# Expert choice by rank, and VectorE's routing work in another order, in a decoder layer with 16 experts

### What does this kernel compute?

```python
def hier_moe(x, w_group, b_group, w_expert, b_expert, w_gate, w_up, w_down):
    xt = x.reshape(B_ * S, D)                                     # 512 tokens x 1024
    g_prob = softmax(xt @ w_group + b_group)                      # 4 groups
    g_w, g_idx = top_k(g_prob, 1)
    e_logits = (xt @ w_expert + b_expert)[of group g_idx]         # 4 experts a group
    e_w, e_idx = top_k(softmax(e_logits), 2)
    e_w = e_w / sum(e_w)
    gid = g_idx * EXPERTS_PER_GROUP + e_idx
    w_tok = g_w * e_w
    combine = one_hot(gid) weighted by w_tok
    for e in range(16):
        h = silu(xt @ w_gate[e]) * (xt @ w_up[e])                 # 1024 -> 512
        y = y + combine[:, e] * (h @ w_down[e])                   # 512 -> 1024
    return y
```

### What was edited?

VectorE finds the choice by rank. For each set of four logits one subtraction of all pairs (4 x 4), one comparison with a constant (0 or the smallest normal number, so that a tie goes to the lower index) and one sum give each logit's rank; the first two tiles' ranks are taken ahead of the last tile's residual, the others behind its logits. Group is rank 0, experts are ranks below 2. The softmax weights and the record addresses, which stood between the copies of the first two `first` columns and `elo(0, 0)`, become two functions that are called after `elo(3, 0)`: `softmax_parts` ahead of `xt_lo(1, 1)` and `records` behind `slots_of(2, EARLY, 6)`. `elo(1, 0)` moves up behind `elo(0, 0)`. ScalarE's exponential moves behind `xt_hi(1, 1)`. TensorE does unit 0 as four high x high products, then four high x low, then four low x high, each pass with its own wait, and the counts of `keep_warm` change. The part of GpSimd is not changed.

```diff
-            keep_warm(32, 4)
+            keep_warm(29, 4)
             pe.wait_ge(s_pool, 4)
             pe.wait_ge(s_mask, 1)
...
             last.then_inc(s_pos, 1)
+            keep_warm(9, 1)
             pe.wait_ge(s_rec, 1)
...
-            keep_warm(24, 1)
+            keep_warm(30, 1)
             pe.wait_ge(s_xg[0], 16)
...
             pe.wait_ge(s_x1tsb, T + 2)
-            pe.wait_ge(s_lo, MIX_UNITS + 1)
...
-            for k in range(4):
-                xs, ws = block(k)
-                high(bank(2), e_hi[:, 0, xs], w_hi[:, 0, ws], w_lo[:, 0, ws], k == 0)
-            pe.wait_ge(s_xtlofirst, 1)
-            for k in range(4):
-                xs, ws = block(k)
-                last = pe.matmul(bank(2), e_lo[:, 0, xs], w_hi[:, 0, ws], start=False, stop=False, skip_group_check=True)
+            pe.wait_ge(s_hi, MIX_UNITS + 1)
+            passes = [(e_hi, w_hi), (e_hi, w_lo), (e_lo, w_hi)]
+            for n, (x, w) in enumerate(passes):
+                if n == 1:
+                    pe.wait_ge(s_lo, MIX_UNITS + 1)
+                elif n == 2:
+                    pe.wait_ge(s_xtlofirst, 1)
+                for k in range(4):
+                    last = pe.matmul(bank(2), x[:, 0, k * P:(k + 1) * P], w[:, 0, k * DE:(k + 1) * DE], start=(n == 0 and k == 0), stop=False,
+                                     skip_group_check=True)
...
             for v0 in range(3):
                 ehi(v0, 0)
-            act.wait_ge(s_rneed, 1)
-            act.activation(r_x, r_x, ACT.Exp).then_inc(s_rexp, 1)
...
             xt_hi(1, 1)
+            act.wait_ge(s_rneed, 1)
+            act.activation(r_x, r_x, ACT.Exp).then_inc(s_rexp, 1)
             silu(0, 2, 0)
...
+            def ranks(t0):
+
+                ls = r_l[:, t0:t0 + 2, :].rearrange("p t (g e) -> p (t g) e", e=4)
+                shape = (P, 2 * (1 + NG), 4, 4)
+                link(dve.tensor_tensor(r_beats, ls.rearrange("p s (a i) -> p s a i", a=1).broadcast_to(shape),
+                                       ls.rearrange("p s (j a) -> p s j a", a=1).broadcast_to(shape), ALU.subtract))
+                tie = cst[:, C_TIE:C_TIE + 16].rearrange("p (a j i) -> p a j i", a=1, j=4)
+                link(dve.tensor_tensor(r_beats, r_beats, tie.broadcast_to(shape), ALU.is_ge))
+                link(dve.tensor_reduce(r_rank[:, t0:t0 + 2, :].rearrange("p t (g e a) -> p (t g) e a", e=4, a=1), r_beats, AX.X, ALU.add))
+
+            ranks(0)
             residual(T - 1, 1)
...
             link(logits_of(T - 1))
-            first_max(r_l, r_hot, r_top, r_first, T * (1 + NG))
-            link(dve.scalar_tensor_tensor(out=r_l2, in0=r_hot[:, :, NG:NL], scalar=-BIG, in1=r_l[:, :, NG:NL], op0=ALU.mult, op1=ALU.add))
-            first_max(r_l2, r_hot2, r_top2, r_first2, T * NG)
-            group = r_hot[:, :, 0:NG]
+            ranks(T // 2)
+            link(dve.tensor_scalar(r_group, r_rank[:, :, 0:NG], 0.5, None, ALU.is_lt))
...
-            link(dve.tensor_tensor(r_both, r_hot[:, :, NG:NL], r_hot2, ALU.add))
-            in_group(r_msk, r_both).then_inc(s_mask, 1)
+            dve.scalar_tensor_tensor(out=four(r_msk), in0=four(r_rank[:, :, NG:NL]), scalar=1.5, in1=group_four,
+                                     op0=ALU.is_lt, op1=ALU.mult).then_inc(s_mask, 1)
...
             slots_of(0, 1, 5)
             slots_of(1, 2, 3)
-            (17 instructions: softmax parts, exponential's input, addresses, weights, s_addr to 2)
             elo(0, 0)
+            elo(1, 0)
+
+            def softmax_parts():
...
+            def records():
...
+                dve.tensor_copy(addr_i[:, :, :].rearrange("p k i -> p (k i)"), r_adr.rearrange("p n a -> p (n a)")).then_inc(s_addr, 1)
+                dve.wait_ge(s_rexp, 1)
...
+                dve.tensor_tensor(weight_of(rec_i[:, :, 1, 2:3]), weight_of(rec_i[:, :, 0, 2:3]), r_x[:, :, NG:NG + 1], ALU.mult).then_inc(s_addr, 1)
...
-            elo(1, 0)
             elo(2, 0)
             place(2)
             place(3)
             elo(3, 0)
+            softmax_parts()
             xt_lo(1, 1)
             slots_of(2, EARLY, 6)
+            records()
             elo(4, 0)
```

More of the change, by code:

```diff
@@ L66 @@
 C_SCAN = C_MASK + 64 * (1 + len(LEVELS))
-C_W4 = C_SCAN + SEQ
-C_E16 = C_W4 + 4
+C_TIE = C_SCAN + SEQ
+C_E16 = C_TIE + 16
 C_REC = C_E16 + NE
@@ L87, in shape_constants @@
     c[:, C_SCAN:C_SCAN + SEQ] = (np.arange(SEQ) % CH != 0)[None]
-    c[:, C_W4:C_W4 + 4] = [4, 3, 2, 1]
+    c[:, C_TIE:C_TIE + 16] = [0 if i < j else np.finfo(np.float32).tiny for j in range(4) for i in range(4)]
     c[:, C_E16:C_E16 + NE] = np.arange(NE)
@@ L297, in build @@
         r_msk = msk_b[:, :].rearrange("p (i e) -> p i e", i=T)
-        r_l, r_hot, r_top, r_first = rcol(T, NL), rcol(T, NL), rcol(T * (1 + NG), 1), rcol(T * (1 + NG), 1)
-        r_l2, r_hot2, r_top2, r_first2 = rcol(T, NE), rcol(T, NE), rcol(T * NG, 1), rcol(T * NG, 1)
-        r_x, r_d, r_both, r_gsum, r_gw, r_q = rcol(T, NG + 1), rcol(T, NG), rcol(T, NE), rcol(T, 1), rcol(T, 1), rcol(T, 1)
+        r_l, r_group, r_hot, r_hot2, r_top = rcol(T, NL), rcol(T, NG), rcol(T, NE), rcol(T, NE), rcol(T, 1)
+        r_rank, r_beats, r_step = rcol(T, NL), rcol(2 * (1 + NG), 4, 4), rcol(T, NE)
+        r_x, r_gsum, r_gw, r_q = rcol(T, NG + 1), rcol(T, 1), rcol(T, 1), rcol(T, 1)
         r_sel, r_pos, r_t16, r_at1, r_adr, r_cnt = rcol(2, T, NE), rcol(T, NE), rcol(2 * T, NE), rcol(T, NE), rcol(2 * T, 1), rcol(1)
@@ L1120, in _ @@
             pe.wait_ge(s_x1tsb, T + 2)
-            pe.wait_ge(s_lo, MIX_UNITS + 1)
-            block = lambda k: (slice(k * P, (k + 1) * P), slice(k * DE, (k + 1) * DE))
-            for k in range(4):
-                xs, ws = block(k)
-                high(bank(2), e_hi[:, 0, xs], w_hi[:, 0, ws], w_lo[:, 0, ws], k == 0)
-            pe.wait_ge(s_xtlofirst, 1)
-            for k in range(4):
-                xs, ws = block(k)
-                last = pe.matmul(bank(2), e_lo[:, 0, xs], w_hi[:, 0, ws], start=False, stop=False, skip_group_check=True)
+            pe.wait_ge(s_hi, MIX_UNITS + 1)
[8 more added lines that the diff above has]
+                                     skip_group_check=True)
             last.then_inc(s_used, 1)
@@ L1860, in _ @@
             link(logits_of(T - 1))
[L1861 to L1870, removed]
-            first_max(r_l, r_hot, r_top, r_first, T * (1 + NG))
-            link(dve.scalar_tensor_tensor(out=r_l2, in0=r_hot[:, :, NG:NL], scalar=-BIG, in1=r_l[:, :, NG:NL], op0=ALU.mult, op1=ALU.add))
-            first_max(r_l2, r_hot2, r_top2, r_first2, T * NG)
-            group = r_hot[:, :, 0:NG]
+            ranks(T // 2)
+            link(dve.tensor_scalar(r_group, r_rank[:, :, 0:NG], 0.5, None, ALU.is_lt))
+            four = lambda v: v.rearrange("p t (g e) -> p t g e", g=NG)
+            group_four = r_group.rearrange("p t (g a) -> p t g a", a=1).broadcast_to((P, T, NG, EPG))
             def in_group(dst, src):
-                four = lambda v: v.rearrange("p t (g e) -> p t g e", g=NG)
-                return dve.tensor_tensor(four(dst), four(src), group.rearrange("p t (g a) -> p t g a", a=1).broadcast_to((P, T, NG, EPG)), ALU.mult)
-            link(dve.tensor_tensor(r_both, r_hot[:, :, NG:NL], r_hot2, ALU.add))
-            in_group(r_msk, r_both).then_inc(s_mask, 1)
+                return dve.tensor_tensor(four(dst), four(src), group_four, ALU.mult)
+            dve.scalar_tensor_tensor(out=four(r_msk), in0=four(r_rank[:, :, NG:NL]), scalar=1.5, in1=group_four,
+                                     op0=ALU.is_lt, op1=ALU.mult).then_inc(s_mask, 1)
             dve.wait_ge(s_used, MIX_UNITS)
@@ L1906, in _ @@
             slots_of(1, 2, 3)
[L1907 to L1924, removed]
@@ L1925, in _ @@
-            elo(0, 0)
+            elo(0, 0)
+            elo(1, 0)
+            def softmax_parts():
+                link(dve.tensor_reduce(r_top, r_l[:, :, 0:NG], AX.X, ALU.max))
+                link(dve.tensor_scalar(r_hot, r_rank[:, :, NG:NL], 0.5, None, ALU.is_lt))
+                link(dve.tensor_scalar(r_hot2, r_rank[:, :, NG:NL], 1.0, None, ALU.is_equal))
+                link(dve.tensor_tensor(r_x[:, :, 0:NG], r_l[:, :, 0:NG], bc(r_top, NG), ALU.subtract))
+                in_group(r_sel[:, 0], r_hot)
+                link(in_group(r_sel[:, 1], r_hot2))
+                link(dve.tensor_tensor(r_step, r_sel[:, 1], r_sel[:, 0], ALU.subtract))
+                link(dve.tensor_tensor(r_step, r_step, r_l[:, :, NG:NL], ALU.mult))
+                dve.tensor_reduce(r_x[:, :, NG:NG + 1], r_step, AX.X, ALU.add).then_inc(s_rneed, 1)
@@ new lines, in records @@
+            def records():
+                link(dve.scalar_tensor_tensor(out=r_pos, in0=pos, scalar=float(NE), in1=e16.broadcast_to((P, T, NE)), op0=ALU.mult, op1=ALU.add))
+                r_sel_flat, r_t16_four = r_sel, r_t16.rearrange("p (k i) e -> p k i e", k=2)
```

(9 more changed lines are left out.)

### What did one profiled run look like?

How to read it: one execution, slowest core, us unless ns; L and a number is a source line. 1 busy time by engine, 2 the same in 40 slices (tenths; PEclk the granted TensorE clock), 3 DMA queues, 4 the chain that set the end, 5 groups by cost and what they waited for, 6 DMA issues and landing times.

```text
span 614.9 us, 9763 instructions
## 1 busy us (share of the span) xinstructions
PE 593.7 (97%) x3691; PEld 478.3 (78%) x3691; DVE 478.1 (78%) x572; ACT 373.9 (61%) x401; POOL 128.2 (21%) x111
## 2 busy tenths in 40 slices
PE   8999999999999999999799999999999999999991
PEld 7878888788888678877688888888888888888880
DVE  3758598794577775446898889888888988888967
ACT  3659434431215984213478877877877777787745
POOL 0004222290000441000484532111110111111010
PEclk9999999999999999999899999999999999999996
DMA  8831233223306002975699999999999999999754
GB/s 325 298 96 60 62 131 114 90 72 78 72 1 205 2 3 102 422 278 225 211 388 419 419 373 366 391 388 394 412 399 390 389 390 388 399 411 395 267 172 136
DMA packets 42573, 155.77 MB, mean 253 GB/s; under 512 B 11955, under 2 KB 12163, under 8 KB 30252
## 3 DMA queue, kind: packets, MB, share of 16 engines
q1 hardware_dynamic: 37516, 138.40, 57.7%
q0 software_dynamic: 5024, 16.92, 10.6%
HBM read 139.96 MB, written 15.34 MB: 253 GB/s over the span
## 4 chain that ended last, share of the span: by engine, by line
PE 92%; DVE 4%; ACT 1%; issue 1%; DMA 1%; DVEq 0%; SPq 0%
PE psum L663 26%; PE psum L665 25%; PE psum L664 25%; PE psum L1063 2%; PE psum L781 2%; PE psum L921 2%; PE psum L898 2%; PE psum L1080 1%; PE psum L885 1%; PE psum L677 1%; DMA cst<-in_c_main 1%; ACT ring L1338 1%; PE psum L823 1%; PE psum L811 1%; PE psum L767 1%
## 5 line engine op out<-in xcount | busy, mean ns | idle before, releaser
L1801 DVE TENSOR_TENSOR w_lo<-ring,w_hi 128x2048 fp32r<-128x2048 f32 x95 | 216.4, 2294 | 23.7 <-ACT w_hi L1371 23.6
L663 PE MATMUL psum<-w_hi,act_hi 128*128 128x512 f32 x538 | 216.5, 402 | 0.8 <-DVE w_lo L1801 0.6
L665 PE MATMUL psum<-w_hi,act_lo 128*128 128x512 f32 x538 | 210.2, 391 | 0.0
L664 PE MATMUL psum<-w_lo,act_hi 128*128 128x512 f32 x538 | 209.9, 390 | 0.0
L1371 ACT ACTIVATE w_hi<-ring 128x2048 fp32r<-128x2048 f32 x96 | 182.1, 1916 | 25.0 <-PE psum L665 22.4
L663 PEld LDWEIGHTS psum<-w_hi,act_hi 128*128 128x128 f32 x538 | 101.2, 188 | 27.0 <-DVE w_lo L1801 4.7
L665 PEld LDWEIGHTS psum<-w_hi,act_lo 128*128 128x128 f32 x538 | 101.0, 188 | 21.8
L664 PEld LDWEIGHTS psum<-w_lo,act_hi 128*128 128x128 f32 x538 | 101.2, 188 | 19.1
L617 POOL DMA_INDIRECT acc_dram<-misc,slots x15 | 25.4, 1693 | 193.7 <-ACT misc L1421 175.9
L1219 ACT ACTIVATE w_hi<-ring 128x2048 fp32r<-128x2048 f32 x17 | 32.6, 1918 | 49.2 <-PE psum L665 47.4
L1530 DVE TENSOR_TENSOR w_lo<-ring,w_hi 128x2048 fp32r<-128x2048 f32 x17 | 39.8, 2344 | 22.3 <-ACT w_hi L1219 22.1
(11 more groups left out here) (254 smaller groups left out, 697.0 us busy)
## 6 DMA issues: line engine op xcount, KB each, us to landing
ring<-in_w_gate SPq DMA_DIRECT2D x32, 1024.0 KB, 17.3
ring<-in_w_up SPq DMA_DIRECT2D x32, 1024.0 KB, 19.1
ring<-in_w_down SPq DMA_DIRECT2D x32, 1024.0 KB, 19.6
ring<-in_w_in SPq DMA_DIRECT2D x13, 1024.0 KB, 6.2
ring<-in_w_o SPq DMA_DIRECT2D x4, 1024.0 KB, 4.8
acc_dram<-ring SPq DMA_DIRECT2D x5, 512.0 KB, 4.0
ring<-in_x SPq DMA_DIRECT2D x2, 1024.0 KB, 6.5
ring<-strip_dram SPq DMA_DIRECT2D x8, 256.0 KB, 4.7
```

The source lines that it names most:

```text
L663: pe.matmul(dst, lh, rh, start=first, stop=False, skip_group_check=True)
L664: pe.matmul(dst, lh, rl, start=False, stop=False, skip_group_check=True)
L665: return pe.matmul(dst, ll, rh, start=False, stop=last, skip_group_check=True)
L1801: dve.tensor_tensor(w_lo[:, v0 % WBUF, :], ring[:, slot, :], w_hi[:, v0 % WBUF, :].bitcast(F32), ALU.subtract).then_inc(s_lo, 1)
```

### What were the times without the change?

| what | value |
|---|---|
| time, median of 3 runs | 617.22 us (616.98 to 617.65) |
| the profiled execution's own time; its span | 616.78 us; 614.9 us |
| busy share of the span: TensorE, VectorE, ScalarE, GpSimd | 97%, 78%, 61%, 21% |
| chain that ended last, share of TensorE | 92% |
| TensorE's granted clock, 292 to 296 us | 1.00 |
| the same, 299 to 300 us and 300 to 301 us | 0.50 and 0.50 |
| the same, 302 to 303 us | 1.00 |
| TensorE busy, 321 to 330 us and 330 to 348 us | 9.00 of 9.00 us and 18.00 of 18.00 us |
| VectorE busy in the same two stretches | 8.04 and 16.07 us |
| DMA share in the same two stretches | 1.01 and 1.02 |
| TensorE's waits, 286 to 375 us, longest | 1.6 us for the chosen mask, 1.2 us for the one-hot rows, 0.7 and 0.4 us for ScalarE |

### Did it help?

Slower: a run takes 2.0% more time than it did.

| | before | after |
|---|---|---|
| median of 4 runs | 617.1 us (616.85 to 617.65) | 629.75 us (628.03 to 631.73) |
| ratio | | 1.020, 95% interval 1.0182 to 1.0217 |
| profiled execution: time, span | 616.78 us, 614.9 us | 628.03 us, 626.2 us |
| TensorE busy, share of span | 593.7 us, 97% | 595.2 us, 95% |
| chain that ended last: TensorE, DMA, GpSimd | 92%, 1%, not shown | 87%, 3%, 2% |

The account below looks back on a forecast made before the run. The prediction took the end to be set by VectorE's serial choice, then by TensorE, busy without gaps from 321 us. It summed 617.2 + 8.5 (wait) + 1.3 (clock) = 627 us, range 622 to 631 us.

Parts of the forecast that it names:

- The chosen mask: On VectorE, a choice of five instead of thirteen dependent instructions brings the mask, first gather and first expert 1.9 us earlier.
- Without the third gather's delay: The shorter choice on VectorE, with unit 1's low part earlier, would alone be worth 0.5 to 2 us.
- The earlier low part of unit 1: Saves TensorE's 0.6 us wait, but VectorE's moved work before unit 4's low part eats most of that.
- The third gather: On GpSimd, issued at 328 to 329 us instead of 315.58 us, landing at about 339 us, perhaps a little earlier.
- The scatters: GpSimd's five before the third gather take 12 to 14 us: 2.5 us each where DMA is fuller, 0.3 us between.
- 8.5 us of delay: The sum's term for TensorE's wait for the third gather, wanted at 329.67 us and landing about 9 us later.
- 1 to 1.5 us were forecast for the clock: Behind TensorE's wait, the clock at 0.50 for some 3 us costs 1 to 1.5 us more.
- The sum: Whole kernel: 617.2 + 8.5 + 1.3 = 627 us, range 622 to 631 us; slower was given 0.91.
- Both terms: The two additions to 617.2 us: 8.5 us for TensorE's wait and 1.3 us for the slow clock behind it.
- The later gathers: Gathers after the third keep their slack, since all moves; no further loss was added for them.

### Why was the prediction right, and where its terms were off?

The kernel took 629.75 us where 627 us (622 to 631) had been forecast; before it took 617.1 us. The main cause is the one forecast: the change moves the last token weight 13 us later on VectorE, GpSimd needs it for its first record scatter and issues the third gather only behind five scatters, and TensorE then waits 10.05 us for the third expert's tokens, in a stretch where it had been busy without a gap. Three runs show it, beside which the kernel before took 617.77 us. With the move alone made in the old kernel it took 631.99 us. With the changed kernel and only the third and fourth gather put ahead of the scatters it took 619.01 us, without that wait. With the third gather behind two scatters instead of five the wait was 1.79 us and the one execution took 621.4 us.

Step by step:

- The chosen mask was forecast 1.9 us earlier: right. The choice went from 3.39 to 1.51 us, and the first expert's transposes from 302.67 to 300.74 us.
- Without the third gather's delay the change was forecast to gain 0.5 to 2 us: right, near the lower end. TensorE reached the transposes of the first expert's hidden values 0.83 us earlier than before and was 0.70 us ahead when the wait for the third gather began. With VectorE's old order put back and the rest of the change kept, the kernel took 616.44 us against 617.77 us, 1.3 us less.
- The earlier low part of unit 1 was forecast to save 0.6 us, of which the moved work eats most: too mild. By the second transposes TensorE was 2.80 us ahead (307.73 for 310.53 us), and at unit 4 it waited 1.65 us for a low part that stood behind the moved work on VectorE, so that at the first expert's transposes of the hidden values it was 0.83 us ahead (320.03 for 320.86 us). That is 1.97 us given back, more than the 0.87 us that TensorE had gained between the first and the second transposes.
- The third gather was forecast to be issued at 328 to 329 us and to land at 339 us: issued at 329.02 us, landed at 338.98 us. The issue is 13.4 us later than before, and GpSimd's five scatters, which start 0.9 us behind the weight, run from 315.34 to 328.71 us right ahead of it.
- The scatters were forecast at 2.5 us each because DMA is fuller there: the duration was about right, the reason wrong. Scatters took 0.97 to 0.98 us with DMA at a share of 1.01 to 1.02, while VectorE stood idle, and 2.02 to 3.07 us at a share of 1.01 to 1.03 while it was subtracting; see the last section.
- 8.5 us of delay were forecast from the wait: 9.35 us at the third transposes (339.02 for 329.67 us), the wait of 10.05 us less the 0.70 us by which TensorE was ahead. The forecast had named about 9 us and allowed for a somewhat earlier landing because the weight ring is full; the DMA share stayed at 0.95 or more until 339 us, and the gather landed no earlier.
- 1 to 1.5 us were forecast for the clock: 1.55 us, by the distance of two fixed points in TensorE's order, 10.82 us against 9.27 us. With the move alone made in the old kernel a wait of 10.06 us was followed by 2.31 us of such loss, so this term varies.
- The sum: 9.35 + 1.55 = 10.9 us where 9.8 us had been added up. The profiled executions differ by 11.25 us and the medians by 12.65 us, since the profiled one was the fastest of the four after. Both terms were a little small. The runs after the change also spread more (3.7 us against 0.8 us); where their further 1.4 us come from stays open, and the clock behind the wait is only a candidate.
- The later gathers were forecast to keep their slack, since all moves: true here, there is no further wait from 340 us on. But it rested on TensorE's later work being 11 us late too. With the third and fourth gather put first, the same late records made ScalarE wait 3.31 us for a weight and TensorE 2.46 us, which is most of why that kernel was at 619.01 and not near 616 us.

The granted clock was 1.00 up to 332 us, fell during the wait to 0.50 and was back at 1.00 from 343 us on, after TensorE had been busy again from 339 us. The Trainium skill's page "TensorE: Matmul & The Clock Gate", section on the HAM clock gate, says that the array runs at 1.2 GHz after idleness and at 2.4 GHz after sustained work; the trace agrees.

### What carries over to other kernels?

Before moving an engine's work later because nobody on that engine waits for it, follow its semaphore to the other engines and read their programs in order: what stands behind the wait there is delayed too, even where it doesn't use the result. Here a block of 17 instructions with slack of its own held up a gather that didn't need it, by 13 us. In-order DMA issuers want their instructions sorted by deadline, and a fix that removes the first late transfer may uncover the next one that depends on the same late data.

### What did the runs show of the hardware that was not expected?

GpSimd's gathers and record scatters took 0.95 to 1.06 us each to issue, unless they began while VectorE was inside a subtraction with two SBUF inputs; then they ended about 0.85 us behind the end of that subtraction. From the changed kernel's timelines, VectorE and GpSimd from 314 us on and then GpSimd while VectorE stood idle (330.59 to 342.09 us):

```profile
314.40 2.29 DVE L1803 TENSOR_TENSOR w_lo<-ring,w_hi 128x2048 fp32r<-128x2048 f32 x1
317.08 2.29 DVE L1803 TENSOR_TENSOR w_lo<-ring,w_hi 128x2048 fp32r<-128x2048 f32 x1
319.89 2.28 DVE L1803 TENSOR_TENSOR w_lo<-ring,w_hi 128x2048 fp32r<-128x2048 f32 x1
```

```profile
315.34 2.23 POOL L591 DMA_INDIRECT slot_dram<-rec_i,addr_i  x1 [15.51 <-DVE rec_i L1937]
317.88 2.35 POOL L591 DMA_INDIRECT slot_dram<-rec_i,addr_i  x1 [0.30 <-issue]
320.54 2.47 POOL L591 DMA_INDIRECT slot_dram<-rec_i,addr_i  x1 [0.30 <-issue]
```

```profile
333.04 0.97 POOL L591 DMA_INDIRECT slot_dram<-rec_i,addr_i  x1 [0.30 <-issue]
334.31 0.98 POOL L585 DMA_INDIRECT misc<-x_dram,first  x1 [0.30 <-issue]
335.60 0.98 POOL L591 DMA_INDIRECT slot_dram<-rec_i,addr_i  x1 [0.30 <-issue]
```

The first three scatters end at 317.57, 320.23 and 323.01 us, the subtractions at 316.69, 319.37 and 322.17 us: 0.88, 0.86 and 0.84 us later. The scatters of 0.97 and 0.98 us fall where the DMA share was 1.01 to 1.02, so full DMA engines alone don't lengthen the issue; and the gather at 297.87 us, begun inside a subtraction, took 1.96 us at shares of 0.40 to 0.89. A subtraction with one input in PSUM did not hold GpSimd. This scatter of the kernel before began inside such a one (304.66 to 305.34 us):

```profile
304.66 0.68 DVE L1962 TENSOR_TENSOR act_lo<-psum,act_hi 128x512 fp32r<-128x512 f32 x1
...
305.01 0.98 POOL L591 DMA_INDIRECT slot_dram<-rec_i,addr_i  x1 [0.30 <-issue]
```

The six traces of this case hold 144 gathers and record scatters. The 54 that began inside a subtraction with two SBUF inputs took 1.87 to 3.10 us and ended 0.8 to 0.9 us behind its end; the other 90, nine of them begun inside a subtraction with one input in PSUM, took 0.95 to 1.06 us. That VectorE's subtraction is what holds GpSimd is read from these times and wasn't tested by a run of its own. The Trainium skill's page "SBUF — State Buffer", section on the two separate sides, says that VectorE and GpSimd share a port pair under an exclusive lock, which a VectorE instruction with two SBUF inputs takes for its whole length against a GpSimd one that reads SBUF; the ends above agree with that.

The landing of a gather, by contrast, goes with the load in these traces: 512 KB landed 4.2 us behind the issue at 296.52 us, with the DMA share between 0.40 and 0.92, and 10.0 us behind the one at 329.02 us, with the share at 0.95 or more. Of the difference 1.4 us is the longer issue (2.43 against 1.05 us); the rest was not taken apart.

Warming matmuls have no fixed length: 29 of them took 3.33 us at a clock of 1.00 and 4.99 us at 0.50 behind the same work (the changed kernel, and the one with VectorE's old order put back), and in the second case they delayed the index matmuls behind them by about 1.4 us, though the mask that these wait for was ready.
